# The last gated add of a transformer layer: residual add of one column half on GpSimd, root's factor joined to the gate product, one store per queue

### What does this kernel compute?

```python
def rms_norm(x, g):
    return x * lax.rsqrt(jnp.mean(x * x, axis=-1, keepdims=True) + EPS) * g

# gt2x: last sixth of silu(c) @ w_mod + b_mod, one row of 1024 for all tokens
# x: the stream after the token-mixing sub-layer (x1 in the kernel), 512 x 1024
y = peer(hx2, w_pq, k1, k2, u_exp, v_exp)      # sum of 128 retrieved experts per token
x = x + gt2x * rms_norm(y, g_post2)
```

### What does the change do?

For the first set of columns VectorE now makes `z = (gate * 1/root) * z` in one operation, and GpSimd adds the residual. For the second set VectorE makes the same product and then adds the residual itself. Both queues wait for both sets and store their 64 x 512 part in one DMA each; there were two of 64 x 256 on each queue.

```diff
@@ sync (and the scalar queue alike, with its own rows and columns)
-            for n in range(2):
-                sp.wait_ge(sem("out_done"), n + 1)
-                sp.dma_start(out[:, n * COL:(n + 1) * COL], y_out[0:OWN, n * COL:(n + 1) * COL]).then_inc(sem("stored"), 16)
-            sp.wait_ge(sem("stored"), 32)
+            sp.wait_ge(sem("out_first_done"), 1)
+            sp.wait_ge(sem("out_last_done"), 1)
+            sp.dma_start(out[:, 0:CH], y_out[0:OWN, :]).then_inc(sem("stored"), 16)
+            sp.wait_ge(sem("stored"), 16)
@@ gpsimd, its last work
+            pool.wait_ge(sem("z_first_set"), 1)
+            nc.gpsimd.tensor_tensor(y_out[:, 0:COL], z[:, 0:COL], x1_nat[:, 0:COL], ALU.add).then_inc(sem("out_first_done"), 1)
@@ vector, its last work
             for n in range(2):
                 mine = slice(n * COL, (n + 1) * COL)
                 dve.wait_ge(piece_used, PIECE_AT["gt2", 5 + n] + 1)
-                chain(nc.vector.tensor_tensor(z[:, mine], gate_bank(n), z[:, mine], ALU.mult))
-                nc.vector.scalar_tensor_tensor(out=y_out[:, mine], in0=z[:, mine], scalar=st(S_YR), in1=x1_nat[:, mine], op0=ALU.mult, op1=ALU.add).then_inc(sem("out_done"), 1)
+                gated_z = nc.vector.scalar_tensor_tensor(out=z[:, mine], in0=gate_bank(n), scalar=st(S_YR), in1=z[:, mine], op0=ALU.mult, op1=ALU.mult)
+                if n == 0:
+                    gated_z.then_inc(sem("z_first_set"), 1)
+                else:
+                    chain(gated_z)
+                    nc.vector.tensor_tensor(y_out[:, mine], z[:, mine], x1_nat[:, mine], ALU.add).then_inc(sem("out_last_done"), 1)
```

More of the change, by code:

```diff
@@ L981, in _ @@
             root(st(S_YR), PS[:, 4, 0:1], D, "y_root")
[L982 to L985, removed]
+            act.wait_ge(sem("out_first_done"), 1)
+            act.wait_ge(sem("out_last_done"), 1)
+            act.dma_start(out[:, CH:D], y_out[OWN:P, :]).then_inc(sem("stored_act"), 16)
+            act.wait_ge(sem("stored_act"), 16)
         @block.vector
```

### What did one profiled run look like?

How to read it: one execution, slowest core, us unless ns; L and a number is a source line. 1 busy time by engine, 2 the same in 40 slices (tenths; PEclk the granted TensorE clock), 3 DMA queues, 4 the chain that set the end, 5 groups by cost and what they waited for, 6 DMA issues and landing times.

```text
span 425.4 us, 3667 instructions; the slowest of 8 cores (420.1 to 425.4 us)
## 1 busy us (share of the span) xinstructions
PE 312.8 (74%) x1302; PEld 119.5 (28%) x1302; DVE 185.0 (43%) x456; ACT 77.7 (18%) x182; POOL 88.6 (21%) x85
## 2 busy tenths in 40 slices
PE   1779899999999996768206755766666596756695
PEld 0258575743444321213101211121010032201122
DVE  0054634113230022033547759754795545445454
ACT  1023214152151200021400400310012010000002
POOL 1040000000000000000702434342444425434500
PEclk9999899999999999898755966595555559565579
DMA  7999999999999999999999999999999999999991
GB/s 194 322 341 339 325 342 337 338 334 334 340 338 346 341 336 346 325 344 302 345 331 344 335 342 344 341 331 341 336 340 333 327 341 330 341 342 341 327 351 62
DMA packets 20629, 138.75 MB, mean 326 GB/s; under 512 B 2481, under 2 KB 3057, under 8 KB 4738
## 3 DMA queue, kind: packets, MB, share of 16 engines
q1 hardware_dynamic: 10640, 69.70, 49.3%
q0 software_dynamic: 9808, 68.69, 47.3%
q10 hardware_dynamic: 162, 0.13, 0.1%
HBM read 138.24 MB, written 0.26 MB: 326 GB/s over the span
## 4 chain that ended last, share of the span: by engine, by line
DMA 47%; PE 38%; DVE 5%; issue 5%; POOL 2%; SPq 1%; ACT 1%; DVEq 0%; ACTq 0%; POOLq 0%
DMA uv<-in_experts,idx 35%; PE PS L444 7%; PE PS L422 7%; DMA raw<-in_o 7%; DMA xT_all<-in_xT_all 5%; PE PS L770 4%; PE PS L529 4%; PE PS L462 2%; POOL uv L394 2%; PE PS L647 2%; PE PS L646 2%; PE PS L688 1%; PE PS L487 1%; SPq L340 1%; PE PS L577 1%
## 5 line engine op out<-in xcount | busy, mean ns | idle before, releaser
L770 PE MATMUL PS<-uv,diag 128*64 128x512 f32 x256 | 104.1, 911 | 78.4 <-DVE diag L1299 78.1
L394 POOL DMA_INDIRECT uv<-in_experts,idx x63 | 77.3, 1227 | 263.9 <-DVE idx L1197 147.2
L1292 DVE SCALAR_TENSOR_TENSOR uv<-uv,h2n 128x1024 f32<-128x1024 f32 x64 | 78.6, 1228 | 83.5 <-DMA uv<-in_experts,idx 83.1
L770 PEld LDWEIGHTS PS<-uv,diag 128*64 128x64 f32 x256 | 17.8, 181 | 153.7 <-DVE diag L1299 130.5
L971 ACT ACTIVATE dots<-dots 128x1 f32<-128x1 f32 x64 | 12.9, 203 | 172.7 <-DVE uv L1292 172.5
L422 PE MATMUL PS<-raw,silu_c 128*32 128x512 f32 x160 | 24.8, 732 | 13.0 <-DMA raw<-in_mod 13.0
L1299 DVE TENSOR_SCALAR diag<-stacked_i,dots,gate_w 128x64 f32<-128x64 f32 x64 | 19.9, 311 | 3.1 <-ACT dots L971 3.1
L529 PE MATMUL PS<-wkv,xT_all 128*128 128x192 f32 x96 | 19.4, 364 | 2.3 <-DMA xT_all<-in_xT_all 2.3
L422 PE MATMUL PS<-raw,h2T 128*64 128x512 f32 x64 | 19.5, 761 | 0.8 <-ACTq L814 0.8
L529 PEld LDWEIGHTS PS<-wkv,xT_all 128*128 128x128 f32 x96 | 18.0, 215 | 6.2 <-DMA xT_all<-in_xT_all 3.9
L444 PE MATMUL PS<-raw,hT 128*64 128x512 f32 x72 | 16.5, 598 | 0.0
(11 more groups left out here) (258 smaller groups left out, 346.3 us busy)
## 6 DMA issues: line engine op xcount, KB each, us to landing
raw<-in_mod SPq DMA_DIRECT2D x20, 1024.0 KB, 18.6
raw<-in_pq SPq DMA_DIRECT2D x8, 1024.0 KB, 33.8
raw<-in_ga SPq DMA_DIRECT2D x4, 1024.0 KB, 22.5
xT_all<-in_xT_all SPq DMA_DIRECT2D x3, 1024.0 KB, 29.7
raw<-in_v SPq DMA_DIRECT2D x3, 1024.0 KB, 20.5
raw<-in_u SPq DMA_DIRECT2D x3, 1024.0 KB, 22.6
raw<-in_pa SPq DMA_DIRECT2D x3, 1024.0 KB, 19.5
raw<-in_o SPq DMA_DIRECT2D x3, 1024.0 KB, 27.0
```

The source lines that it names most:

```text
L394: nc.gpsimd.indirect_dma_start(out=uv[:, n % N_UV, :], out_offset=None, in_=inp["experts"], in_offset=bass.IndirectOffsetOnAxis(ap=idx[:, ...
L770: last = nc.tensor.matmul(half_rows(h, 6), diag[:, n % 8, :], uv[:, n % N_UV, D + h * CH:D + (h + 1) * CH], start=n == 0, stop=n == SLOTS - 1)
L1292: nc.vector.scalar_tensor_tensor(out=u, in0=u, scalar=1.0, in1=h2n[:, :], op0=ALU.mult, op1=ALU.mult, accum_out=dots[:, n:n + 1]).then_inc ...
```

### How fast was the old version?

| | before |
|---|---|
| median of 3 runs | 424.74 us (424.29 to 435.25) |
| profiled execution | 427.16 us |
| its span on the slowest core | 425.4 us (cores 420.1 to 425.4) |
| mean granted TensorE clock, the eight cores | 0.797 to 0.813 |
| busy: PE, DVE, ACT, POOL | 74%, 43%, 18%, 21% |
| mean DMA rate over the span | 326 GB/s |

### What was expected?

It took VectorE's four back-to-back operations before the last store as the limit of the last five microseconds. Stores 0.3 us sooner and 0.15 us longer summed to about -0.15 us, giving 424.6 us, range 423.7 to 425.7 us.

### What happened to the run time?

New time over old: 1.0068, so slower.

| | before | after |
|---|---|---|
| median | 424.81 us (6 runs) | 427.70 us (6 runs) |
| ratio after / before | | 1.0068, 95% interval 1.0048 to 1.0088 |
| spans of the cores | 420.1 to 425.4 us | 421.9 to 425.9 us |
| mean granted TensorE clock | 0.797 to 0.813 | 0.800 to 0.818 |

The kernel takes 2.9 us more. The clock and the mean DMA rate (326 GB/s) are those of before, and nothing ahead of the last operations was changed.

The account below looks back on a forecast made before the run.

Parts of the forecast that it names:

- has nothing else to do by then: End of the kernel: GpSimd taken as free for its 256-element add from 421.4, ending at 422.2 to 422.4.
- The strongest way to the other side: GpSimd's add, slowed beside VectorE on the same tiles, takes 2.2 us and ends 0.9 us late; kernel 425.8 us.
- The first product with the scalar in 0.48 us, and the second 0.40 us behind it: VectorE's last operations: first product ends at about 421.38; second doesn't wait for it and ends at 421.8.
- GpSimd's add in 0.75 to 0.9 us: First set's residual: 256 elements at 2.9 ns each, from 421.4 plus 0.05 to 0.1 us for the signal.
- VectorE's add of the second set in 0.42 us, with GpSimd's arm ending last: VectorE's add ends near 422.26, 0.43 us sooner; GpSimd's add ends later, at 422.2 to 422.4.
- Stores 0.3 us sooner: Final output stores: start near 422.4, after GpSimd's add, 0.3 us sooner than before.
- 0.1 to 0.2 us for the store of 128 KB: Final stores, 128 KB instead of 64 KB on both queues: this much added to the 2.2 us to land.

### Why was the prediction wrong?

The prediction was 424.6 us, a gain of about 0.15 us, in a range of 423.7 to 425.7 us. The kernel took 427.70 us where it had taken 424.81, 0.68% more.

**The cause of the loss.** The change gives GpSimd an operation at the very end of the program, and GpSimd closes its part with a drain, an instruction of its sequencer, that lasts 5.73 us beyond that operation. ScalarE's drain, the last of the others and 0.008 us long, had ended 2.4 us earlier. Before the change GpSimd's drain opened among its last DMAs, more than 20 us ahead of the end, and was over 2.1 to 2.7 us before ScalarE's on every core. The end now comes 7.25 us after the start of the first gate product, and came 4.42 us after it before (medians of the eight cores). Four changed kernels show it. With the add back on VectorE and the rest of the change kept, the ratio to the kernel before fell from 1.0068 to 1.0018. With the kernel before and one 0.10 us clear of an unread column added on GpSimd at the same late moment, it was 1.0077; with the same clear 3.4 us sooner, 1.0012 with an interval that holds 1. And with GpSimd's DMAs moved to SyncE's queue, as loads of fixed expert rows, the add stayed where it was and the drain shrank from 6.49 to 0.83 us on every core of the one execution.

**Where the step failed.** The prediction said that GpSimd "has nothing else to do by then" and so put the price of a late GpSimd operation at its own length. In the trace of before GpSimd is not busy after 404 us, but its drain was open from 400.35 to 422.47, which isn't counted as busy. The prediction followed the stores' path to its end and took that for the end of the program; what showed in its place is the drain's 5.73 us. The strongest way to the other side was thought to be an add of 2.2 us, with a kernel of 425.8 us; the add took 0.72 us, and the loss came from what follows it.

The Trainium skill, page "VectorE: DVE Perf Modes", section "The DRAIN you can't avoid", puts the runtime's drains ahead of and behind a kernel at about 12 ns on all five engines. The drains here carry a line of the kernel in the trace, so they needn't be the ones that it means, and the measured times decide: ScalarE's took 8 ns and SyncE's 7 ns, behind stores that had already been seen, VectorE's 697 ns, most of it beside its last operation, and GpSimd's 6,490 ns.

**The terms of the sum, one by one.**

- The first product with the scalar in 0.48 us, and the second 0.40 us behind it: right (418.66, 419.06).
- GpSimd's add in 0.75 to 0.9 us, from 2.9 ns an element: it took 0.72, 2.8 ns an element, and began 0.09 us after the product ended. Near enough.
- VectorE's add of the second set in 0.42 us, with GpSimd's arm ending last: wrong way round. It took 0.66 us and ended at 420.23, 0.28 us after GpSimd's at 419.95. Alone on VectorE, the same add took 0.42. The Trainium skill, page "SBUF — State Buffer", section "SBUF: two separate sides", says that a VectorE operation with two SBUF inputs and a GpSimd operation that reads SBUF exclude each other on a shared pair of ports, the later one waiting for the earlier. The trace agrees in direction only: the VectorE add that overlapped GpSimd's by 0.38 us took 0.24 us more than alone. Had it waited for GpSimd's whole add and then taken its 0.42 us, it would have ended at 420.37, an estimate from these rows; it ended at 420.23, and the measurement decides.
- Stores 0.3 us sooner: they were issued 0.16 us sooner after the first product (1.67 instead of 1.83 us). The slower add took 0.24 us of the gain, and the step from the last operation to the issue grew from 0.03 to 0.10 us.
- 0.1 to 0.2 us for the store of 128 KB: mis-sized. From issue to ScalarE's drain it took 2.91 us and not 2.37, so 0.54 us. With two stores per queue, and GpSimd's add kept, it was 2.51 us.

So these terms alone, 0.16 us gained and 0.54 lost, would have made the change a loss of 0.4 us even without the drain, where a gain of 0.15 was forecast. The kernel without GpSimd's DMAs agrees: its tail is 4.85 us against 4.42, a loss of 0.4 us. In the kernel with both adds on VectorE it is 5.06 us, a loss of 0.6, and its measured ratio of 1.0018 lies clear of 1 (1.0005 to 1.0031).

**What stays open.** What the drain does in those 5.73 us wasn't found. It isn't simply a wait for data: behind an add or a clear it ended 5.73 us after that operation, though the last packet of GpSimd's queue had ended 3.9 to 8.2 us before the drain did, and in the kernel before, with DMAs alone at GpSimd's end, it ended 3.2 us after that packet. Whether the number of its DMAs, or their kind, sets the length wasn't tried; the one run without them took away all.

### What carries over to other kernels?

Where GpSimd issues DMAs, let it finish its last operation some 6 us before the end, here 3.4 us before the last store is issued (5.73 less the 2.37 us that the store needs), or give that operation to another engine: a late one of 0.10 us cost 0.8% here. Behind its DMAs the drain ended 3.2 us after their last packet, so these too have to be done by then. Both lengths are of this one program. Read the tail as a difference of its own: the time from the last busy record, or from the moment that the last store was seen, to the end of the span. Here that rest grew from 0.4 us behind the store to 2.9 us, and it names the cost where the chain of waits stops with the last operation. A store that joins two also gives up the head start of the first: one DMA fewer per queue made the last store take 0.4 to 0.6 us longer from its issue here.

### What did the runs show of the hardware that wasn't expected?

- GpSimd's closing drain ended 5.73 us after its last operation in all of the kernels with an operation behind its DMAs, on every core within 0.01 us, whether that was an add of 0.72 us or a clear of 0.10 us. Without any GpSimd DMA in the program it ended within 0.1 us of the add.
- Behind DMAs alone, in the kernel before, it stayed open for 22 to 25 us and ended 3.2 to 3.3 us after the last packet of GpSimd's queue on every core.
- A VectorE add of two SBUF tiles of 128x256 took 0.66 us beside GpSimd's add and 0.42 us without it.
- VectorE's closing drain ended 0.05 us after its last operation in the kernels before and after, so a drain alone isn't long.
- A 64x512 store of 128 KB landed after 2.4 us (SyncE) and 2.7 to 2.9 us (ScalarE), one of 64 KB after 1.9 to 2.1 and 2.2 to 2.3 us. The Trainium skill, page "DMA: Bandwidth & Descriptors", section "Anatomy of one DMA — SWDGE (gpsimd) path", fits a GpSimd DMA as about 2.0 us and the bytes over 436 GB/s. By that 64 KB more would be 0.15 us, an estimate; these stores, from other queues and two at once, took 0.3 to 0.7 us more, and the measurement decides.
